# Modulation chunks as fp32 products, split slots counted by split units, and another order of raw units

### What does this kernel compute?

```python
s_lat = jax.nn.silu(c)
s_ctx = jax.nn.silu(c_ctx)
for layer in range(DEPTH):
    mod = s_lat @ w_ada[layer] + b_ada[layer]
    mod_c = s_ctx @ w_ada[layer] + b_ada[layer]
    sh1, sc1, g1, sh2, sc2, g2 = jnp.split(mod[:, None, :], 6, axis=-1)
    ...
    u = modulate(rmsnorm(h, norm1_g[layer]), sh1, sc1)
    uc = modulate(rmsnorm(hc, norm1_g[layer]), csh1, csc1)
    ...
    y_conv = short_conv_mixer(u, w[:, :Q0], conv_w[layer], rows)
    ...
    h = h + g2 * channel_mixer(layer, u2, ffn_w1, ffn_w3, ffn_w2, moe_router, moe_w1, moe_w3, moe_w2)
```

### What was edited?

The eight units of the four first chunks are no longer split. TensorE takes each 128x128 block of a raw unit as the stationary operand, in fp32, and moves the two conditioning columns, so that the result stands in columns at once; the rows, VectorE's copies of them and their turns are gone for these chunks. A semaphore raw_used frees their raw slots. The slots of whi and wlo are counted by split units instead of by position in the stream. The last four raw units come after the dense steps 25, 27, 29 and 30 instead of 25 to 28. The first pair of units of the convolution (layer 0) and of the dense stage is worked with the second unit two and a half steps behind. In the convolution, the modulation of the chunk before is taken ahead of the products of the unit.

```diff
+N_DIRECT = 2 * len(ADA_FIRST)
-RAW_AFTER.update({2 * i + 2 if i < 12 else 13 + i: (*ADA_LAT[i // 2], i % 2) for i in range(16)})
+RAW_AFTER.update({f: (*ADA_LAT[i // 2], i % 2) for i, f in enumerate((*range(2, 26, 2), 25, 27, 29, 30))})
...
     for cc in ADA_FIRST:
-        ada(0, cc)
+        ada(0, cc, False)
...
 def holder(pos):
 
-    q = pos - SLOTS
-    while q >= 0 and not STREAM[q][1]:
-        q -= SLOTS
-    return ORDINAL[q] + 1 if q >= 0 else 0
+    return max(0, ORDINAL[pos] - SLOTS + 1)
+
+
+def slot_of_split(pos):
+
+    return ORDINAL[pos] % SLOTS
...
-FIRST_SPLITS = {0: 6, 1: 7, 2: 8, 3: 9, 5: 10}
+FIRST_SPLITS = {2: 8, 3: 9, 5: 10}
...
-                    sp.wait_ge(lo_ready, 2 * (n - SLOTS) + half + 1)
+                    if n - SLOTS < N_DIRECT:
+                        sp.wait_ge(raw_used, 2 * (n - SLOTS) + half + 1)
+                    else:
+                        sp.wait_ge(lo_ready, lo_count(n - SLOTS, half))
...
-                    nc.scalar.activation(whi[n % SLOTS][:, c], raw[n % SLOTS][:, c], ACT.Copy).then_inc(hi_ready, 1)
+                    nc.scalar.activation(whi[slot_of_split(n)][:, c], raw[n % SLOTS][:, c], ACT.Copy).then_inc(hi_ready, 1)
...
             def modulation(l, cc, name, n=2):
 
-                dve.wait_ge(*t.full(name))
+                if l == 0 and cc in ADA_FIRST:
+                    dve.wait_ge(raw_used, 4 * (ADA_FIRST.index(cc) + 1))
+                else:
+                    dve.wait_ge(*t.full(name))
...
-            split_to(3)
-            ada_rows(0, ADA_FIRST[0])
-            split_to(4)
...
-            ada_rows(1, ADA_FIRST[1])
             modulation(0, ADA_FIRST[0], f"turn {ADA_FIRST[0]}")
-            split_to(5)
             modulation(0, ADA_FIRST[1], f"turn {ADA_FIRST[1]}")
...
-                if kt == 0:
-                    ada_rows(2, ADA_FIRST[2])
-                if kt == 1:
+                if kt == 2:
                     modulation(0, ADA_FIRST[2], f"turn {ADA_FIRST[2]}")
-                if kt == 2:
-                    ada_rows(3, ADA_FIRST[3])
                     modulation(0, ADA_FIRST[3], f"turn {ADA_FIRST[3]}")
...
                         dve.wait_ge(*t.full(f"conv {l} {c} 0"))
-                        if l == 0 and c in ADA_LATER:
-                            split_to(POS[f"conv{l}", c] + 3)
+                        if l == 0:
+                            for cc in ADA_LATER.get(c - 1, []):
+                                modulation(0, cc, f"turn {cc}")
+                            if c in ADA_LATER:
+                                split_to(POS[f"conv{l}", c] + 3)
...
-            rows(ADA_FIRST[0])
-            rows(ADA_FIRST[1])
-            turn_rows(0, ADA_FIRST[0])
-            norm_sum("1 0", KT - 1, NT)
-            turn_rows(1, ADA_FIRST[1])
-            spread_rstd(NT)
-            for i in (2, 3):
-                rows(ADA_FIRST[i])
-                turn_rows(i, ADA_FIRST[i])
...
+            def straight(cc, part, half):
+
+                n = POS["ada", 0, cc, part]
+                if part == half == 0:
+                    pe.wait_ge(*t.free(f"turn {cc}"))
+                ps = bank_of(f"turn {cc}")
+                pe.wait_ge(raw_loaded[n % SLOTS][half], 16 * (n // SLOTS + 1))
+                for kk in (2 * half, 2 * half + 1):
+                    kt = 4 * part + kk
+                    for j in range(4):
+                        last = mm(ps[:, 2 * j:2 * j + 2], raw[n % SLOTS][:, kk * 512 + j * P:kk * 512 + j * P + P],
+                                  condf[:, kt, :], start=kt == 0 and j == 0, stop=kt == KT - 1 and j == 3,
+                                  skip_group_check=True)
+                last.then_inc(raw_used, 1)
+
+            for i, cc in enumerate(ADA_FIRST):
+                for part in range(2):
+                    for half in range(2):
+                        straight(cc, part, half)
+                        if (i, part, half) == (2, 0, 0):
+                            norm_sum("1 0", KT - 1, NT)
+                        if (i, part, half) == (2, 1, 0):
+                            spread_rstd(NT)
...
+                steps = [(kt, i) for kt in kts for i in range(len(units))]
+                if apart:
+                    steps = sorted(steps, key=lambda s: s[0] + 2.5 * s[1])
...
-                columns(u[0:2], W, range(KT), names[0:2], u_hi, u_lo, u_part)
+                columns(u[0:2], W, range(KT), names[0:2], u_hi, u_lo, u_part, apart=l == 0)
...
-                            columns([at, POS["ffn", 1]], NT, range(KT), names, u_hi, u_lo, u_ready)
+                            columns([at, POS["ffn", 1]], NT, range(KT), names, u_hi, u_lo, u_ready,
+                                    apart=True)
```

More of the change, by code:

```diff
@@ L208, in plan_fills @@
     for i, cc in enumerate(ADA_FIRST):
-        f.add(f"rows {cc}", (0, 1, 2, 0)[i], ORDINAL[POS["ada", 0, cc, 1]])
-    for i, cc in enumerate(ADA_FIRST):
-        f.add(f"turn {cc}", (4, 5, 6, 4)[i])
+        f.add(f"turn {cc}", (4, 5, 6, 4)[i], 0)
     def norm(tag, bank=0):
@@ L358, in backbone @@
             scaled = sb("scaled", [P, 2, NT])
-            ada_row_first = sb("ada_row_first", [4, 2, 512])
         with ExitStack() as stack:
-            ada_row_later = tensors(stack)("ada_row_later", [4, 2, 512])
+            ada_row = tensors(stack)("ada_row", [4, 2, 512])
         with ExitStack() as stack:
@@ L438, in backbone @@
         raw_loaded = [[sem(f"raw_loaded{i}_{half}") for half in range(2)] for i in range(SLOTS)]
+        raw_used = sem("raw_used")
         hi_ready, lo_ready, unit_used = sem("hi_ready"), sem("lo_ready"), sem("unit_used")
@@ L550, in chunk_earlier, with lo_count @@
             return kind[i] if i >= 0 else None
-        def ada_row(i):
-            return (ada_row_first if i < len(ADA_FIRST) else ada_row_later)[:, i % 2, :]
+        def lo_count(n, half):
+            return 2 * (n - N_DIRECT) + half + 1
         def mod_col(l, j, kt, s):
@@ L595, in load_rest @@
                         for half, c in enumerate(HALVES):
-                            sp.wait_ge(lo_ready, i * (2 * SLOTS) + (2 * (first + j - SLOTS) + half + 1))
+                            sp.wait_ge(lo_ready, i * (2 * SLOTS) + lo_count(first + j - SLOTS, half))
                             sp.dma_start(raw[slot][:, c],
@@ L912, in split @@
                     dve.wait_ge(hi_ready, t.at(hi_ready, 2 * ORDINAL[n] + 1 + i))
-                    TTn(wlo[n % SLOTS][:, c], raw[n % SLOTS][:, c], whi[n % SLOTS][:, c].bitcast(f32),
+                    TTn(wlo[slot_of_split(n)][:, c], raw[n % SLOTS][:, c], whi[slot_of_split(n)][:, c].bitcast(f32),
                         ALU.subtract).then_inc(lo_ready, 1)
-            ahead = [0]
+            ahead = [N_DIRECT]
             def weigh(n):
@@ L936, in weigh @@
                         last.then_inc(lo_ready, 1)
-                        dve.wait_ge(lo_ready, 2 * n + 1 + kk // 2)
+                        dve.wait_ge(lo_ready, lo_count(n, kk // 2))
                     else:
@@ L964, in ada_rows @@
                 dve.wait_ge(*t.full(name))
-                nc.vector.tensor_copy(ada_row(i), bank_of(name)[0:4, :]).then_inc(read_of(name), 1)
+                nc.vector.tensor_copy(ada_row[:, i % 2, :], bank_of(name)[0:4, :]).then_inc(read_of(name), 1)
             def modulation(l, cc, name, n=2):
-                dve.wait_ge(*t.full(name))
+                if l == 0 and cc in ADA_FIRST:
+                    dve.wait_ge(raw_used, 4 * (ADA_FIRST.index(cc) + 1))
+                else:
+                    dve.wait_ge(*t.full(name))
                 j, kt = cc // 2, 4 * (cc % 2)
@@ L1093, in _ @@
                     if l == 0:
-                        for cc in ADA_LATER.get(c - 1, []):
+                        for cc in ADA_LATER.get(c - 1, []) if c >= CT else []:
                             modulation(0, cc, f"turn {cc}")
@@ L1459, in arrived @@
             def arrived(n, half=1):
-                pe.wait_ge(lo_ready, t.at(lo_ready, 2 * n + half + 1))
-                return n % SLOTS
+                pe.wait_ge(lo_ready, t.at(lo_ready, lo_count(n, half)))
+                return slot_of_split(n)
             pe.wait_ge(*t.next(small_lo, DEPTH + 2))
@@ L1523, in turn_rows @@
                 for j in range(4):
-                    last = mm(ps[:, 2 * j:2 * j + 2], ada_row(i)[:, j * P:j * P + P], comb, start=True, stop=True)
+                    last = mm(ps[:, 2 * j:2 * j + 2], ada_row[:, i % 2, j * P:j * P + P], comb, start=True, stop=True)
                 last.then_inc(full_of(name), 1)
@@ L1537, in sum_chunk @@
                 last.then_inc(full_of(name), 1)
-            rows(ADA_FIRST[0])
-            rows(ADA_FIRST[1])
-            turn_rows(0, ADA_FIRST[0])
-            norm_sum("1 0", KT - 1, NT)
-            turn_rows(1, ADA_FIRST[1])
-            spread_rstd(NT)
-            for i in (2, 3):
-                rows(ADA_FIRST[i])
-                turn_rows(i, ADA_FIRST[i])
```

(29 more changed lines are left out.)

### What does the profiler show before the change?

One profiled execution on the slowest core, in us unless ns is written; L12 is line 12 of the kernel. 1 busy time (PEld: TensorE's weight loads), 2 busy tenths in 40 slices (PEclk: granted clock), 3 DMA queues, 4 the chain that ended last, 5 costly groups with the idle time before them and its releaser, 6 DMA issues.

```text
span 1817.8 us, 25506 instructions
## 1 busy us (share of the span) xinstructions
PE 1711.6 (94%) x8420; PEld 1400.9 (77%) x8420; DVE 1338.7 (74%) x1832; ACT 973.3 (54%) x1240; POOL 40.8 (2%) x35
## 2 busy tenths in 40 slices
PE   5789998899999999899888999999999999999997
PEld 2566887778888887788777787888878787877876
DVE  6665557486766644567465988898888898889887
ACT  6334236332222212342354777777777787777775
POOL 0000000200000000200110000000000000000000
PEclk7899999999999999899987999999999999999998
DMA  7365221246455544253132999999899999999995
GB/s 291 119 207 186 70 71 37 80 148 220 154 195 177 171 139 141 92 163 98 42 116 83 359 340 334 348 320 361 304 361 317 347 350 324 361 310 360 318 345 207
DMA packets 111229, 407.41 MB, mean 224 GB/s; under 512 B 12352, under 2 KB 12352, under 8 KB 111040
## 3 DMA queue, kind: packets, MB, share of 16 engines
q1 hardware_dynamic: 111168, 406.59, 64.1%
HBM read 405.49 MB, written 1.05 MB: 224 GB/s over the span
## 4 chain that ended last, share of the span: by engine, by line
PE 55%; DMA 16%; DVE 13%; issue 7%; ACT 6%; DVEq 1%; ACTq 0%; POOL 0%; SPq 0%; POOLq 0%
PE bank L1455 16%; DMA raw<-stream 16%; PE bank L1457 16%; PE bank L1456 16%; DVE wlo L913 8%; ACT whi L632 4%; PE bank L1868 2%; DVE h L1383 1%; PE bank L1535 1%; PE bank L1599 1%; PE bank L1513 1%; PE bank L1733 1%; PE bank L1484 1%; DVE hid L1420 0%; PE bank L1524 0%
## 5 line engine op out<-in xcount | busy, mean ns | idle before, releaser
L632 ACT ACTIVATE whi<-raw 128x1024 fp32r<-128x1024 f32 x712 | 735.7, 1057 | 464.0 <-PE bank L1457 267.6
L913 DVE TENSOR_TENSOR wlo<-raw,whi 128x1024 fp32r<-128x1024 f32 x712 | 847.2, 1222 | 146.0 <-ACT whi L632 131.3
L1455 PE MATMUL bank<-whi,xe_hi 128*128 128x512 f32 (+1 forms) x768 | 294.2, 383 | 6.4 <-DVE wlo L913 5.7
L1457 PE MATMUL bank<-whi,xe_lo 128*128 128x512 f32 (+1 forms) x768 | 287.3, 374 | 0.0
L1456 PE MATMUL bank<-wlo,xe_hi 128*128 128x512 f32 (+1 forms) x768 | 286.8, 373 | 0.0
L1455 PE MATMUL bank<-u_hi,whi 128*128 128x512 f32 (+1 forms) x672 | 253.2, 377 | 32.5 <-DVE wlo L913 12.6
L1456 PE MATMUL bank<-u_lo,whi 128*128 128x512 f32 (+1 forms) x672 | 250.1, 372 | 0.0
L1457 PE MATMUL bank<-u_hi,wlo 128*128 128x512 f32 (+1 forms) x672 | 249.8, 372 | 0.0
L1455 PEld LDWEIGHTS bank<-whi,xe_hi 128*128 128x128 f32 x768 | 144.3, 188 | 44.6 <-DVE wlo L913 20.1
L1455 PEld LDWEIGHTS bank<-u_hi,whi 128*128 128x128 f32 x672 | 131.1, 195 | 56.8 <-DVE wlo L913 19.6
L1457 PEld LDWEIGHTS bank<-whi,xe_lo 128*128 128x128 f32 x768 | 144.3, 188 | 27.1
(11 more groups left out here) (238 smaller groups left out, 1895.4 us busy)
## 6 DMA issues: line engine op xcount, KB each, us to landing
raw<-stream SPq DMA_DIRECT2D x768, 512.0 KB, 5.8
h<-tokens SPq DMA_DIRECT2D x1, 2048.0 KB, 14.1
out<-result SPq DMA_DIRECT2D x2, 512.0 KB, 2.6
par<-params SPq DMA_DIRECT2D x1, 721.5 KB, 4.2
```

The costliest lines, as they stand in the source:

```text
L632: nc.scalar.activation(whi[n % SLOTS][:, c], raw[n % SLOTS][:, c], ACT.Copy).then_inc(hi_ready, 1)
L913: TTn(wlo[n % SLOTS][:, c], raw[n % SLOTS][:, c], whi[n % SLOTS][:, c].bitcast(f32), ALU.subtract).then_inc(lo_ready, 1)
L1455: mm(dst, a_hi, b_hi, start=start, stop=False)
L1457: return mm(dst, a_lo, b_hi, start=False, stop=stop)
```

### How long did it take before?

| what | value |
|---|---|
| time, median of 3 runs | 1819.35 us (1815.72 to 1820.04) |
| time of the profiled execution | 1819.76 us |
| its span | 1817.8 us |
| TensorE (PE) busy | 1711.6 us, 94% |
| VectorE (DVE) busy | 1338.7 us, 74% |
| ScalarE (ACT) busy | 973.3 us, 54% |
| moved by DMA | 407.41 MB, 224 GB/s |
| share of the chain that ended last | PE 55%, DMA 16%, DVE 13%, issue 7%, ACT 6% |

### Did it help?

New time over old: 0.9919, so faster.

| | before | after |
|---|---|---|
| time, median of 6 runs each | 1819.69 us (1815.72 to 1826.29) | 1805.51 us (1799.52 to 1810.89) |
| ratio, 95% interval | | 0.9919 (0.9889 to 0.9948) |
| span of the profiled execution | 1817.8 us | 1797.4 us |
| TensorE busy | 1711.6 us | 1727.9 us |
| VectorE busy | 1338.7 us | 1316.4 us |

The change saves 14.2 us by the medians. The profiled executions differ by 20.4 us, but 5.5 of them arise behind the first columns of layer 1, where the change alters no work: that rest took 1052.2 us before and 1046.8 after, and between 1044.3 and 1056.1 us in the nine kernels of this document. So the parts are compared by when TensorE reaches five places.

What follows compares the result with a forecast made beforehand. TensorE was taken to bound the stretch changed, by its own work and waits on its feeders. Terms +12.5 - 4 - 8 - 7 - 2 = -8.5 us gave about 1810 us, 8 in 10 between 1790 and 1823.

Steps and rivals of the forecast that it cites:

- Direct products at the low clock: Four first chunks: 256 new records at 0.23 us take 59 us at the half clock; columns start at 69, not 58.5.
- a clock that rises: Four first chunks: at the full clock the 256 records take by estimate 30 us, and the whole 1793 us.
- The first pair would take 24 us instead of 22, as its inputs still come from VectorE: Convolution columns: some 24 us for what took 22, ending at 93 instead of 80.4, 12.5 us late.
- The gap behind the first pair would shrink by 4 us: Convolution: the next split starts earlier, so the gap from 80.4 to 89.1 us loses some 4 us.
- The early modulation, ahead of the splits and the convolution arithmetic, would give 8 us: Convolution: columns start at 123 instead of 126.1; 3 us at two or three places, some 8 with the clock.
- The dense stage would give 9 us: 7 by the raw order, 2 by the staggering, little by the slots.: Dense stage: new raw order removes VectorE's accumulator wait, 7 us; staggering at its start gives 2 us.
- the slots by split units bring little, since TensorE is full there: Dense stage: counting slots by split units brings little, as TensorE is full there; no size given.

Runs made afterwards that it cites:

- preheated kernel: The changed kernel with 44 products of 256 moving columns in fp32r added ahead of the first direct product; 1802.94 us in one run.

### Why was the prediction right, and where it was not?

The forecast was 1810 us, 9.4 below the median it started from; measured were 1805.5 us, 14.2 below the kernel before. Its form was right, a later start paid for by gains behind it, but one step took a part to be idle that is worth 15 us beside another part, and the terms were off. At layer 1 the forecast had 8.5 us gained, and 14.9 were: of the difference some 5 us arose up to the convolution's third unit, which it had too late, and some 2 in the dense stage.

- **The main cause of the measured outcome** is that TensorE waits less in two stages, less the cost of the direct products, the fp32 products that have the raw blocks of the first chunks as weights. In the convolution the modulations that came late for TensorE are gone (7.3 us), and so is most of the idle time behind the first pair (2.4 us); in the dense stage a stall of TensorE behind a raw unit is gone, and a wait near the stage's start (11.3 us together). Against that the columns start 5.9 us later. With the four first chunks computed as rows again and all other parts in, the kernel reaches layer 1 27.9 us before the old one (737.7 against 765.6 us) and takes 0.9833 of its time; with the direct products it reaches it 14.9 us before and takes 0.9919. So the direct products take 13.0 us back. 10.4 of them stand at the end of the convolution stage already; the other 2.6 come from the clock, which near 300 us was low in the one kernel and high in the other, and may be chance.
- **Direct products at the low clock** was right. The forecast had 256 records of 0.23 us, 59 us; they took 0.214 us, 55 us, and the columns started at 64.5 instead of 69. It is the clock: with 44 wide products ahead of them 20 of their records fell in 2 us at the granted clock 1.00, then 21 in 4 us at 0.50 once it had fallen, 4 us on. The Trainium skill, page "TensorE: Matmul & The Clock Gate", section "What's actually happening", has an idle array at 1.2 GHz and a busy one at 2.4 GHz; the trace agrees on the levels, but here 57 us without a gap in TensorE's rows did not raise the clock. In the section "LDWEIGHTS (loading the stationary operand)" the page counts the 128 columns of a weight load at 1.2 per ns, an estimate of 107 ns by that page; the records here, each with a weight load of its own, followed each other every 214 ns, twice that. For a clock that rises the forecast gave 1793 us; halving its own 59 us would have given 1781, and it did not say what takes the 12 us between.
- **The first pair would take 24 us instead of 22, as its inputs still come from VectorE** was wrong in its reason. Counted to the end of its second unit, the pair took 23.3 us before and 23.6 after, so nothing was added. VectorE had split the first unit by 57.1 us, 7 us before the columns began, but the second only from 66.7 us on, and the staggering keeps TensorE from waiting for it: with the staggering undone alone the same pair had a wait of 1.73 us inside, and the kernel was 6.7 us later at layer 1.
- **The gap behind the first pair would shrink by 4 us** was right in kind and too large. From the end of the pair to the third unit it was 7.3 us before and 4.6 after, with TensorE idle 2.4 us less over the whole of it.
- **The early modulation, ahead of the splits and the convolution arithmetic, would give 8 us** was right in the convolution stage: with it undone alone, the stretch from the third unit to the last turn took 79.3 us instead of 72.0. But of these 7.3 us only 2.4 were left at layer 1. The clock fell in the changed kernel at two places where it stayed up in the other, behind the last turn (1.6 us) and near 300 us (3.0 us with the last steps of the scans).
- **The dense stage would give 9 us: 7 by the raw order, 2 by the staggering, little by the slots.** The total was 11.3. The stall took 7.1 us from the first sum on, as forecast, and its mechanism was as forecast: a raw unit's wait for its accumulator, 10.8 us of VectorE, and 5.5 us of TensorE behind it. With the old order put back alone the stage took 401.2 us instead of 392.1. The staggering gave nothing measurable here: undone alone, the stage kept its 392.2 us. That 2 us stood for it in a sum that lost 4.2 us at the same place was luck. The step that failed is "the slots by split units bring little, since TensorE is full there". With the slots by position and all else new, the stage took 407.1 us, 15.0 more than with the new slots, as ScalarE waited up to 19.8 us for a slot and TensorE three times, 10.5 us in all, for a late modulation. TensorE was full only while a raw unit followed each dense step; the new order ends that at step 26, and from there the slots by position come free one unit too late. With the old order the slots gave 2.2 us, so the step had the old order right and not the one it was to be used with.

Open remains which part took the wait of 2.25 us near 388 us away, at the start of the dense stage. It is gone with the staggering undone and also with the slots undone; undoing both at once was not tried, and that either suffices is only argued.

### What carries over to other kernels?

A part that takes work off two engines that are not the last to end does not pay for work added to the one that is, even where its inputs come ready: undo each part alone and compare when the critical engine reaches fixed places, since the end of the program here varied by 12 us where the kernels do the same, and the clock alone moved single places by 1.6 and 2.7 us. Look at waits in an order of work that is to be changed too: the slots were worth 2 us in the old order and 15 in the new one. Where an engine works in program order, put the short instruction that frees a bank ahead of the long ones, even if nobody seems to wait for it in the row at hand.

### What did the runs show of the hardware?

- Products with two moving columns and 128x128 fp32 weights filled TensorE's rows (31 us in one piece) and still ran at the low clock, and they let a raised clock fall: in the one run with 44 wide products ahead, from 1.00 to 0.50 about 4 us after they began. One product of 256 columns beside each of them, 0.64 us for the two, did not change that in 84 us.
- The granted clock can read 1.00 in the first stretches of a trace while products are spaced as at 0.50: in the kernel after it reads 1.00 from 64 to 68 us while products of 512 columns stand 0.43 us apart, and 1.00 from 68 on at 0.23 us. Only the spacing tells there. In the preheated kernel, where a change came early, the readings 1.00 and 0.50 fit the spacings from 15.6 us on.
- Behind short waits the clock can be at either level in kernels that do the same work there. Near 300 us the columns restarted at 0.77 us in the changed kernel, and at 0.47 us in the one with the late modulation, which arrived 5 us later, and in the one with the old raw order, which arrived 1.0 us earlier; that gave those two 2.7 us to the next wait. Behind the last turn the same two kernels kept the clock up where the other seven lost it, 78.4 us against 80.0 to the next wait. That it depends on when the place is reached is likely, but it was not tried by itself.
